# A decoder layer on eight cores: three column units started on the first half of x, two gate buffers folded into a third, fourteen load slots for thirteen

## What was changed

Four things are done together.

1. `make_schedule` begins with units 0, 1 and 2 on half 0 and then all three on half 1; group slabs start behind the sixth unit slab instead of the fourth. The first loads are reordered to suit, ACT and DVE split six slabs by hand instead of four, and the planner's constants follow (`landed_us`, `CHAIN_US`, `split_times`, the place of `rstd`).
2. `glT` and `ga` are no longer buffers of their own: both become the first half of `y_own`, the place of ya. ACT writes the attention's gate there only after `yb` is done.
3. The 4 KB per partition (of the two 2 KB buffers) that this frees become one more load slot: `STAGES` is 14.
4. The dump of x1's squares goes to `rstd`, and waits for the last softmax (`probs_ready`), not for ya's turn.

```
-    units = [("unit", u, s) for s in range(2) for u in range(2)]
-    units += [("unit", u, s) for u in range(2, len(UNITS) - 3) for s in range(2)]
+    units = [("unit", u, s) for s in range(2) for u in range(3)]
+    units += [("unit", u, s) for u in range(3, len(UNITS) - 3) for s in range(2)]
...
-        if i >= 3:
-            fill(early * (i - 2) // (gaps + 1))
+        if i >= 5:
+            fill(early * (i - 4) // (gaps + 1))
...
-    first = ([("w", 0)] + [("x", i) for i in range(4)] + [("w", 1), ("x", 4), ("x", 5), ("w", 2), ("x", 6), ("x", 7),
-                                                          ("w", 3)])
+    first = ([("w", 0)] + [("x", i) for i in range(4)] + [("w", 1), ("w", 2), ("x", 4), ("x", 5), ("x", 6), ("w", 3),
+                                                          ("x", 7)])
...
-STAGES = 13
+STAGES = 14
...
-CHAIN_US = [DONE_US[3] + 7]
+CHAIN_US = [DONE_US[4] + 5]
...
-    at(6, "rstd", us=DONE_US[5])
+    at(4, "rstd")
...
-        ga = sb("ga", [P, SEQ])
-        glT = sb("glT", [P, HEADS, OWN])
...
+        glT = y_own[:, 0:HEADS, :]
+        ga = glT.rearrange("p h n -> p (h n)")
...
+                        if kind == "ga":
+                            sc.wait_ge(yb_ready, 1)
...
-                            wait_kept(sc, ("ya_turn", 0))
+                            sc.wait_ge(probs_ready, QUAD)
```

More of the change, by code:

```diff
@@ L78, in fill @@
         taken = max(taken, upto)
-    units = [("unit", u, s) for s in range(2) for u in range(2)]
-    units += [("unit", u, s) for u in range(2, len(UNITS) - 3) for s in range(2)]
+    units = [("unit", u, s) for s in range(2) for u in range(3)]
+    units += [("unit", u, s) for u in range(3, len(UNITS) - 3) for s in range(2)]
     units += [("unit", u, s) for s in range(2) for u in range(len(UNITS) - 3, len(UNITS))]
-    gaps = len(units) - 4
+    gaps = len(units) - 6
     early = len(between) - FILL_SLABS - V_FILL - LAST_FILL
@@ L168, in landed_us @@
 def landed_us(w):
-    return 1.62 * LOAD_OF["w", w] - 5.4
-CHAIN_US = [DONE_US[3] + 7]
+    return 1.62 * LOAD_OF["w", w] - 2.9
+CHAIN_US = [DONE_US[4] + 5]
 for head in range(1, HEADS):
@@ L219, in split_times @@
 def split_times():
-    places = []
+    places = [(CHAIN_US[0] - 1, CHAIN_US[0] + 4.5)]
     for head in range(HEADS):
@@ L225, in split_times @@
     hi = lo = 0
-    for i in range(4, len(SPLIT_SLABS)):
+    for i in range(6, len(SPLIT_SLABS)):
         w = SPLIT_SLABS[i]
         kind, n, s = SLABS[w]
-        if i < 6:
-            place = (DONE_US[w - 6 if w > 8 else 2],) * 2
-        elif i < 8:
-            place = places[i - 6]
+        if i < 7:
+            place = (DONE_US[3] + 0.1,) * 2
+        elif i < 10:
+            place = places[i - 7]
         elif kind == "rows" and n >= SPLITS - 1:
@@ L868, in _ @@
             x_square(0)
+            split_hi(2)
             x_square(1)
@@ L871, in _ @@
             x_hi(5)
-            split_hi(2)
             x_hi(6)
+            split_hi(3)
             x_hi(7)
-            split_hi(3)
-            for i in range(2, XT_SLABS):
+            for i in range(2, 5):
                 x_square(i)
+            split_hi(4)
+            for i in range(5, XT_SLABS):
+                x_square(i)
+            split_hi(5)
             for w in range(len(STEPS)):
@@ L915, in _ @@
                             wait_taken(sc, n)
-                            wait_kept(sc, ("ya_turn", 0))
+                            sc.wait_ge(probs_ready, QUAD)
                             if c == 1:
                                 sc.wait_ge(x1_squared, 1)
-                            sc.activation(ga[:, :], x1[:, c, :], ACT.Square, accum_out=x1_ss[:, c:c + 1])\
+                            sc.activation(rstd[:, :], x1[:, c, :], ACT.Square, accum_out=x1_ss[:, c:c + 1])\
                                 .then_inc(x1_squared, 1)
@@ L1044, in _ @@
             split_lo(1)
+            split_lo(2)
             x_add(1)
@@ L1047, in _ @@
             x_lo(5)
-            split_lo(2)
             x_lo(6)
+            split_lo(3)
             x_lo(7)
-            split_lo(3)
             dve.wait_ge(x_split, KC)
@@ L1057, in _ @@
                 x_add(i)
+                if i == 3:
+                    split_lo(4)
+            split_lo(5)
             for w in range(len(STEPS)):
```

## What the kernel has to compute

```
h = rms_norm(x, norm_g)                              # per token
q, k, v, g_attn, xr, g_lru, m_attn, m_lru = split(h @ w_in)
ya = block_sparse_attention(norm(q), norm(k), v) * silu(g_attn)
yb = rg_lru(causal_conv(xr), two gate matrices per head) * silu(g_lru)
merged = sigmoid(m_attn) * (ya @ w_up_attn) + sigmoid(m_lru) * (yb @ w_up_lru)
x = x + merged @ w_out
x = x + (p @ w_ple) * sigmoid(rms_norm(x, ple_norm_g) @ w_ple_gate + b_ple_gate)
```

## The kernel as it stood

| | us |
|---|---|
| median of 3 runs (498.38 to 500.0) | 499.41 |
| profiled execution: its own time | 500.6 |
| profiled execution: span of its slowest core (core 5) | 499.1 |
| spans of the other cores | 494.1 to 498.5 |
| TensorE busy on core 5 | 466.5 (93%) |
| DVE, ACT busy | 186.2, 182.3 |
| moved by DMA | 147.62 MB, 296 GB/s over the span |

### Profiler output for the unedited kernel

The page is one execution under the profiler, slowest core; times in us unless marked ns, Lnnn a source line. Parts: engine busy times, 40 slices in busy tenths (PEclk is TensorE's granted clock), DMA queues, the critical chain, the costliest instruction groups (busy, mean ns, idle before and its releaser), DMA issues.

```text
span 499.1 us, 6521 instructions; the slowest of 8 cores (494.1 to 499.1 us)
## 1 busy us (share of the span) xinstructions
PE 466.5 (93%) x2209; PEld 270.2 (54%) x2209; DVE 186.2 (37%) x214; ACT 182.3 (37%) x232; POOL 46.8 (9%) x65
## 2 busy tenths in 40 slices
PE   1979999999999999999999999999999999999663
PEld 1756656665566556556556556438888733333111
DVE  2757747656573833521441015281110011100101
ACT  4765187665767560150250032353232100012100
POOL 1620133222322120000000000000000000000000
PEclk9989999999999999999999999999999999999999
DMA  7979997796669769978779899999999999999993
GB/s 210 311 227 305 340 319 241 221 323 253 226 249 302 274 220 315 359 242 302 271 223 302 280 319 337 329 336 344 339 326 341 332 343 341 349 345 341 348 314 130
DMA packets 33448, 147.62 MB, mean 296 GB/s; under 512 B 3844, under 2 KB 4996, under 8 KB 25992
## 3 DMA queue, kind: packets, MB, share of 16 engines
q1 hardware_dynamic: 32408, 146.28, 87.3%
q10 hardware_dynamic: 1008, 0.92, 0.7%
HBM read 146.66 MB, written 0.52 MB: 295 GB/s over the span
## 4 chain that ended last, share of the span: by engine, by line
PE 84%; DMA 10%; SPq 3%; DVE 1%; issue 0%; ACT 0%; DVEq 0%; ACTq 0%
PE bank L664 33%; PE bank L654 12%; PE bank L655 11%; PE bank L656 11%; DMA stages<-w_slabs 10%; PE bank L677 3%; PE bank L690 3%; PE bank L678 3%; PE bank L679 3%; SPq L561 3%; PE bank L705 1%; PE bank L772 1%; PE bank L774 1%; PE bank L773 1%; PE bank L793 1%; PE bank L797 1%
## 5 line engine op out<-in xcount | busy, mean ns | idle before, releaser
L654 PE MATMUL bank<-act,w_hl 128*128 128x512 f32 x256 | 105.3, 411 | 14.5 <-DVE act L1013 10.9
L655 PE MATMUL bank<-act,w_hl 128*128 128x512 f32 x256 | 101.6, 397 | 0.0
L656 PE MATMUL bank<-act,w_hl 128*128 128x512 f32 x256 | 101.2, 395 | 0.0
L664 PE MATMUL bank<-stages,x_own 128*64 128x512 f32 x396 | 92.1, 600 | 0.0
L654 PEld LDWEIGHTS bank<-act,w_hl 128*128 128x128 f32 x256 | 49.0, 192 | 45.5 <-issue 36.0
L1006 DVE TENSOR_TENSOR w_hl<-stages,w_hl 128x1024 fp32r<-128x1024 f32 x37 | 46.1, 1253 | 61.7 <-ACT w_hl L836 61.4
L656 PEld LDWEIGHTS bank<-act,w_hl 128*128 128x128 f32 x256 | 49.1, 192 | 10.9
L655 PEld LDWEIGHTS bank<-act,w_hl 128*128 128x128 f32 x256 | 49.3, 192 | 9.6 <-issue 0.2
L836 ACT CAST w_hl<-stages 128x1024 fp32r<-128x1024 f32 x37 | 38.2, 1040 | 39.5 <-DMA stages<-w_slabs 17.0
L664 PEld LDWEIGHTS bank<-stages,x_own 128*64 128x64 f32 x396 | 25.7, 136 | 49.5 <-issue 49.5
L1082 DVE SCALAR_TENSOR_TENSOR xc<-xr_pad,cols,xc 128x512 f32<-128x512 f32 x32 | 27.3, 852 | 3.9 <-DVE xr_pad L1073 1.4
(11 more groups left out here) (205 smaller groups left out, 490.5 us busy)
## 6 DMA issues: line engine op xcount, KB each, us to landing
stages<-w_slabs SPq DMA_DIRECT2D x132, 512.0 KB, 7.1
stages<-w_pairs SPq DMA_DIRECT2D x21, 1024.0 KB, 24.3
late_stages<-w_pairs SPq DMA_DIRECT2D x11, 1024.0 KB, 21.0
lru_stages<-w_pairs SPq DMA_DIRECT2D x7, 1024.0 KB, 20.1
ring_stages<-w_pairs SPq DMA_DIRECT2D x6, 1024.0 KB, 24.2
lru_stages<-w_slabs SPq DMA_DIRECT2D x10, 512.0 KB, 6.7
stages<-xT SPq DMA_DIRECT2D x8, 512.0 KB, 12.2
late_stages<-w_slabs SPq DMA_DIRECT2D x8, 512.0 KB, 9.6
```

Source lines behind the costliest of these rows:

```text
L654: pe.matmul(dst, hi, act[:, k, 0, :], start=k == 0, stop=False)
L655: pe.matmul(dst, hi, act[:, k, 1, :], start=False, stop=False)
L656: mm = pe.matmul(dst, lo, act[:, k, 0, :], start=False, stop=k == KC - 1)
L664: mm = pe.matmul(dst[a * OWN:(a + 1) * OWN, :], own, slab[:, a * SEQ:(a + 1) * SEQ], start=k == 0, stop=last)
```

## On the chip

Faster: a run takes 0.67% less time than it did.

| | before | after |
|---|---|---|
| median of all runs, us | 499.74 (498.38 to 521.0, 6 runs) | 496.96 (494.94 to 562.03, 6 runs) |
| median without the slow runs, us | 499.63 | 495.96 |
| ratio after / before, 95% interval | | 0.9933 [0.991, 0.9957] |
| profiled execution: time, slowest span | 500.6, 499.1 (core 5) | 495.68, 494.1 (core 1) |
| spans of all cores in it | 494.1 to 499.1 | 490.8 to 494.1 |

A forecast was written before the change was run, and what follows sets the result against it. TensorE sets the pace until about 285 us, then a fixed 207.2 us of loads; 3.58 + 1.61 - 0.3 + 0.9 = 5.8 us off 500.6 gives 494.8, taken as 494.3 us (forecast's range 492.4 to 496.2; 8 in 10: 492.0 to 498.0).

The forecast's parts named there:

- The stall: TensorE's waits ahead of the second halves of units 0 and 1: 0.45 + 3.13 = 3.58 us would go.
- The clock: TensorE's slow clock in the 24 matmuls from 34.29 us, behind the wait: 1.61 us would go.
- The three new tight places: Slab 4's split, the sums of squares, unit 3's bank: slack 0.0, 0.3, 0.8 us; 0.3 us of new waiting taken.
- The first `late` load: First loads into the `late` buffers, at 284.99 us before: to go out at 279 us or a little before.
- What that load is worth: From the first `late` load, loads take a fixed 207.2 us, output 6.9 more; TensorE's later gains count for nothing.
- the freed slot's 0.9 us: At the 285 us gate, the fourteenth slot lets the first `late` load go one group slab earlier: 0.9 us, bounds 0 and 1.56.
- The memory's sharing: Cores ending together share memory bandwidth in the tail: at most 0.6 us of the gain given back; nothing taken.
- the tail keeps its time: Rival 1: the last loads do not move with TensorE, whose tail waits grow instead; 498.5 to 499.4 us, 8%.
- new waits take a part: Rival 2: slab 4's split or unit 3's bank late by 1.5 us or more, or later gates; 496 to 498 us, 13%.
- the recurrence's chain is late: Rival 3: TensorE waits at each head's gates, 1.1 to 1.5 us at seven heads; 501.3 to 504.1 us, 8%.
- the slot does nothing: Rival 4: the freed load slot's 0.9 us is lost; 495.2 us, its chance counted within the forecast's 69%.

The follow-up runs named there:

- chip B: Another chip, where the unaltered changed kernel was run again against before: 499.17 us against 503.00, ratio 0.9929.
- e7: Before with seven more matmuls in TensorE's wait ahead of unit 1's second half, on chip B: 502.12 us, ratio 0.9985 to before.
- e8: Changed kernel with 12 more group matmuls (5.2 us of TensorE) near 318 and 326 us: 500.66 us, ratio 1.0017 to before.
- e1: Before with only the fourteenth load slot, the shared buffers and the waits these need: 499.84 us, ratio 1.0006 to before.
- e2: Changed kernel with 13 slots, separate gate buffers and the old waits, so the new start only: 496.69 us, ratio 0.9946 to before.
- e9: The new start only again (13 slots, separate gate buffers), beside the changed kernel on one more chip: 496.54 us, ratio 0.9925 to before.
- the third one: Third profiled execution of the unaltered changed kernel, on one more chip: 495.61 us, ratio 0.9913 to before.

## Review

### Why the prediction was right, and where it was not

**The stall: right.** But for one, the waits between 24 and 61 us are gone. In the profiled execution before they were 2.1, 4.4, 3.6, 2.5, 2.3, 3.6, 1.2 and 2.2 us on cores 0 to 7 (unit waits and the wait for the sums), 2.7 in the mean; in the one after only core 6 has one, of 0.80 us.

**The clock: right on the slowest core, rare elsewhere.** Before, the half-unit behind the wait took 8.1 us on core 2, 7.3 on core 4 and 7.2 on core 5 against 5.5 to 5.7 on the others, so 1.6 to 2.5 us on three cores, 0.7 in the mean. After, it is 1.00 on all cores of this execution; on chip B, cores 6 and 7 of the changed kernel had 0.81 from 34 to 42 us. What the clock is worth in the kernel's time e7 left open.

**The three new tight places: right, at the low end.** Slab 4's split was in time on seven cores (its parts, 33.7 + 1.04 + 1.23, make 36.0 and not the 36.1 that the prediction has), the sums and unit 3's bank on all (DVE's take on core 1 was done at 50.7 us, PE wanted it at 52.02). The 0.3 us taken for it measured 0.1 in the mean (core 6's 0.80).

**The first `late` load: right.** The latest core's went out at 279.1 us against 285.2, 6.1 us earlier, where the sum had 5.8; in the mean of the cores it was 5.2.

**What that load is worth: wrong, and this is the step that failed.** The prediction took the end as that moment plus 207.2 us and said that nothing PE does after it counts. From the earlier trace rows it had read the first of SP's waits alone; the 51.3 us for v slabs and the 10.4 us for x1's load, all behind 285 us, stood in the same trace. In fact it was 206.7 us in the mean before and 208.0 after, and e8 shows that PE's time at 318 to 326 us, far behind that moment, still counts nearly in full. The first `late` load moved by 5.2 us in the mean, the v gate by 4.3 and the last landing by 3.9. The 0.9 between the first two is the slab that changed sides (first `late` load to v gate is 95.8 us in before and e1, 96.7 in after, e2 and e9): the prediction put it down to the slot ("slab 120 and not 121") and counted it as a gain of the end. At the v gate PE has done the same work in both kernels, and it is no gain there. So the freed slot's 0.9 us is a term that was mis-sized: it measured 0 alone and 0.5 to 0.7 beside the new start, of another cause.

**One execution's slowest core for all of them: too good.** Stall and clock were read from core 5 of one execution (5.19 us). It is among the worst of eight: the same two terms make 3.4 us in the mean (2.7 and 0.7). That the forecast's range held is in part luck: of the 5.8 us summed, 1.8 for these terms and the slot's 0.9 were not there on the average core, and the range was wide enough for both. Over the first comparisons the cores' mean span went from 495.89 to 492.53 us, and that of the slowest core from 498.2 to 494.5, 3.7 us. The profiled pair itself gives 500.6 - 495.7 = 4.9 us: cores 2 and 5 reached the v gate at 381.0 and 380.8 us before, core 6 as the last at 375.8 after, and the last landings were at 492.1 and 487.1. In the mean the v gate moved by 4.3 us here, of which stall and clock explain 3.4; the rest lies within what two executions differ by (against the third one's 375.2 it moved by 3.3).

**The memory's sharing: nothing seen.** The cores end within 3.3 us now, and core 1 moves 337 GB/s from 277.60 to 453 us, where core 5 moved 336. The Trainium skill, HBM Reference, section Specifications, gives two cores that stream together less each than one alone; by that rule 0.6 us would have been given back. V gate to landing was 110.9 us before and 111.2 and 110.5 in two executions after, so no run here shows it.

**The rivals.** That the tail keeps its time, that new waits take a part, or that the recurrence's chain is late: none came. The measured time touches the 496 to 498 us of the second, but not by its cause: new waits were 0.1 us. That the slot does nothing, which the prediction had as 495.2 us, is the nearest, and with the smaller size of the mean stall (499.6 - 3.4 = 496.2) it comes near the 495.96 measured.

### What to carry to other kernels

A queue of loads that never seems to stop may still be stopped in turn by several waits for the same engine. Each is a gate, and in this kernel the end hung on the last one at which the transfers ran dry. So list every wait of the load queue behind the one that you have found, with the loads in hand at each. An extra piece of work of known length, put ahead of, between and behind the gates, tells in three runs where an engine's time counts. And where the time is that of the slowest of eight cores and the cores differ by 5 us, read the stall on all eight before its sum is taken off the time.

### What the runs showed of the hardware

The same wait does not always cost the clock. Core 1 and core 5 of before both stood about 3.1 us ahead of the same half-unit; core 1 went on at a granted 1.00, and core 5 at 0.79 from 34 to 42 us. Core 4 stood only 2.25 us, and its half-unit took 7.3 us at a granted 0.77 (31.0 to 38.4 us). Core 1 and core 4:

```profile
33.46 0.47 PE L654 MATMUL bank<-act,w_hl 128*128 128x512 f32 x1 [3.14 <-DVE w_hl L1006]
```

```profile
31.00:38.40 7.40, 7.37 (x26) 5.68 (x28) 6.98 (x6) 5.20 (x6) 0.00 (x0) 0.77 0.92 333
```

The clock also fell with no wait just ahead of it. On chip B, core 7 of the changed kernel was busy without a break from 24 to 42 us:

```profile
24.00:34.00 10.00, 10.00 (x44) 8.25 (x44) 8.68 (x11) 7.79 (x10) 2.10 (x4) 0.94 0.97 286
34.00:42.00 8.00, 8.00 (x32) 6.66 (x31) 7.00 (x6) 3.52 (x4) 0.00 (x0) 0.81 0.99 325
```

Chips differ. On chip B the changed kernel's cores had granted clocks of 0.96 to 0.98 over the run, on the others 0.99 to 1.00. Core 0 there, busy all but 0.8 us of these 280, fell late in the program:

```profile
200.00:284.00 84.00, 84.00 (x365) 49.19 (x364) 20.71 (x21) 20.41 (x24) 0.00 (x0) 1.00 0.87 287
284.00:440.00 156.00, 155.18 (x838) 86.74 (x838) 34.31 (x38) 36.73 (x50) 0.00 (x0) 0.93 0.98 332
440.00:480.00 40.00, 40.00 (x160) 12.87 (x158) 3.67 (x6) 5.93 (x9) 0.00 (x0) 0.86 1.00 338
```

There before took 503.1 us and the changed kernel 499.2, and the v gate came 2.9 us later than on the first chip with the end 2.9 us later too. That fits what e8 showed, with a slower clock in place of extra work, but before was not profiled on that chip.
